# Sigmoids computed as tanh, early table loads and a reordered recurrence in a two-block transformer kernel

## The diff under test

Sigmoids become `0.5 + 0.5*tanh(x/2)`, with the halves folded into VectorE operations that stand there already or into constants that are scaled once. One-column activations request Sqrt right after the exponentials and Exp in level 1. In the levels, the ends and the first score maximum move behind level 1's mask; `ax` and the last turn of T move from their own beats into level 5; scores 2 and 3, their maxima and exponentials move to later beats; the affine step of the normalisation goes from VectorE to ScalarE for three of the four pairs. `lows(12)`, the lower halves of the last input blocks, goes ahead of VectorE's wait for `lora_act`. The core of the diff:

```diff
-SIDE = {"nr": ["scores0"], "ak": ["max0"], "l2": ["exp0", "weights0"],
+SIDE = {"nr": ["scores0"], "l1": ["max0"], "l2": ["exp0", "weights0"],
         "l3": ["turn0", "turned0", "scores1", "max1"], "l4": ["exp1", "weights1"],
-        "l5": ["turn1", "turned1", "scores2", "max2"], "x": ["exp2", "weights2"],
-        "wu": ["turn2", "turned2", "scores3", "max3", "exp3"],
-        "gh": ["weights3"], "s2": ["up", "turn3"], "s3": ["decay", "up_gate", "turned3"],
+        "l5": ["turn1", "turned1", "scores2"], "x": ["max2", "exp2", "weights2"], "wu": ["turn2", "turned2"],
+        "gh": ["scores3", "max3", "exp3"], "s2": ["up", "weights3"], "s3": ["turn3", "decay", "up_gate", "turned3"],
 # TensorE
-                    pe.wait_ge(s["lora_act"], 1)
+                    pe.wait_ge(s["lora_act"], 4)
...
                         bonus(ct)
+                        ax(ct)
+                        for hh in range(2):
+                            pe.wait_ge(s["rk_tm"], 12 * ct + 10 + hh + 1)
+                            turn_t(hh)
...
             def wu(ct):
-                for hh in range(2):
-                    pe.wait_ge(s["rk_tm"], 12 * ct + 10 + hh + 1)
-                    turn_t(hh)
 # ScalarE
-                    actv(GLO[:, :], GLO[:, :], ACT.Sigmoid)
+                    actv(GLO[:, :], GLO[:, :], ACT.Tanh, scale=0.5)
...
-                    actv(W[:, 0, :], bank(0, 1), ACT.Sigmoid, bias=pr("w_decay0", ct))
-                    actv(W[:, 1, :], bank(1, 1), ACT.Sigmoid, bias=pr("w_iclr0", ct)).then_inc(s["rk_sig"], 1)
+                    actv(W[:, 0, :], bank(0, 1), ACT.Tanh, bias=pr("w_decay0", ct), scale=0.5)
+                    actv(W[:, 1, :], bank(1, 1), ACT.Tanh, bias=pr("w_iclr0", ct), scale=0.5).then_inc(s["rk_sig"], 1)
...
                     actv(W[:, 3, :], W[:, 3, :], ACT.Exp).then_inc(s["rk_exp"], 1)
+                    actv(sml[:, 60:61], cs("eps", 0, 1), ACT.Sqrt)
...
                     if l == 1:
                         if ct:
                             var(ct - 1)
+                        actv(sml[:, 60:61], cs("eps", 0, 1), ACT.Exp)
...
-                    elif l < 5:
+                    elif l < LEVELS - 1:
                         copied(ct, l - 1, flat((Vtok, Btok, Ktok)[l - 2][:, :, :]))
+                        if ct and l == 3:
+                            affine(ct - 1)
+                    elif l == LEVELS - 1:
+                        ax(ct)
+                        turned_t(LEVELS)(ct)
...
             def wu(ct):
-                turned_t(LEVELS)(ct)
...
+            def affine(ct):
+                W = Wt[ct % 2]
+                act.wait_ge(s["rk_vs"], 2 * ct + 2)
+                actv(W[:, 1, :], W[:, 1, :], ACT.Identity, bias=pr("ln_x_b", ct),
+                     scale=pr("ln_x_w", ct)).then_inc(s["rk_sd"], 1)
 # VectorE
+            lows(12)
             dve.wait_ge(s["lora_act"], 2)
             link(v.tensor_tensor(lam_n, lam_e[:, 1:2], lam_e[:, 0:1], ALU.subtract))
...
-            lows(12)
+            link(v.tensor_scalar(pr("k_a", 0, 4), pr("k_a", 0, 4), 0.5, None, ALU.mult))
+            v.tensor_scalar(pr("w_decay0", 0, 8), pr("w_decay0", 0, 8), 0.5, None, ALU.mult).then_inc(s["lora_act"], 1)
+            v.tensor_scalar(GLO[:, :], GLO[:, :], 0.5, 0.5, ALU.mult, ALU.add).then_inc(s["lora_act"], 1)
...
-                    link(v.tensor_scalar(W[:, 0, :], W[:, 0, :], -DECAY_SCALE, None, ALU.mult))
+                    link(v.tensor_scalar(W[:, 0, :], W[:, 0, :], -0.5 * DECAY_SCALE, -0.5 * DECAY_SCALE, ALU.mult, ALU.add))
...
-                    link(v.tensor_tensor(W[:, 1, :], W[:, 4, :], W[:, 1, :], ALU.mult))
+                    link(v.scalar_tensor_tensor(out=W[:, 1, :], in0=W[:, 1, :], scalar=1.0, in1=W[:, 4, :],
+                                                op0=ALU.add, op1=ALU.mult))
...
                     masked(AKRK, hh, 1)
-                ends(ct)
...
                     if ct and l == 4:
-                        normed(ct - 1, 2)
+                        normed(ct - 1, 1)
...
-                    if ct and l == 3:
-                        normed(ct - 1, 1)
+                    if l == 1:
+                        ends(ct)
```

More of the change, by code:

```diff
@@ L850, in last_var @@
                     var(ct)
-            main = {"nr": nr, "ak": ak, "x": ax, "wu": wu, "gh": gh, "y1": y1, "y": y, "mu": last_mu, "var": last_var}
+            main = {"nr": nr, "ak": ak, "wu": wu, "gh": gh, "y1": y1, "y": y, "mu": last_mu, "var": last_var}
             main |= {f"l{l}": level(l) for l in range(1, LEVELS)} | {f"s{c}": enter(c) for c in range(2, NCH)}
@@ L1433, in _ @@
             roots(0)
-            main = {"ak": before_mu, "x": ax, "wu": wu, "gh": gh, "mu": last_mu, "var": last_var}
+            main = {"ak": before_mu, "wu": wu, "gh": gh, "mu": last_mu, "var": last_var}
             main |= {f"l{l}": turned_t(l) for l in range(1, LEVELS)}
@@ L2024, in hat @@
                                            in1=by_tok(W[:, 3, :]), op0=ALU.mult, op1=ALU.mult)
-                    v.tensor_tensor(BT[:, :], W[:, 1, :], W[:, 7, :], ALU.mult).then_inc(s["rk_hat"], 1)
+                    v.scalar_tensor_tensor(out=BT[:, :], in0=W[:, 1, :], scalar=0.5, in1=W[:, 7, :], op0=ALU.mult,
+                                           op1=ALU.mult).then_inc(s["rk_hat"], 1)
             def last_in(ct):
@@ L2134, in var @@
             def var(ct):
-                dve.wait_ge(s["rk_sd"], ct + 1)
+                dve.wait_ge(s["rk_sd"], 2 * ct + 1)
                 v.reciprocal(vn, vn).then_inc(s["rk_vr"], 1)
@@ L2141, in normed @@
                 if step == 0:
[L2142 to L2146, removed]
+                    dve.wait_ge(s["rk_vs"], 2 * ct + 1)
+                    v.tensor_tensor(W[:, 1, :], W[:, 1, :], mb[:, 1, :], ALU.mult).then_inc(s["rk_vs"], 1)
                 else:
+                    dve.wait_ge(s["rk_sd"], 2 * ct + 2)
                     v.tensor_tensor(R[:, ct, :], W[:, 1, :], ev[:, ct % 2, 2:S + 2], ALU.mult).then_inc(s["rk_done"], 1)
@@ L2169, in _ @@
                             "decay": decay, "key_norm": key_norm, "roots": key_root, "hat_r": hat_r, "scaled": scaled, "hats": hats, "hat": hat, "ends": last_in, "ends_r": ends_r})
-            for step in range(3):
-                normed(3, step)
+            dve.wait_ge(s["rk_vs"], 7)
+            link(v.tensor_tensor(Wt[1][:, 1, :], Wt[1][:, 1, :], mb[:, 1, :], ALU.mult))
+            link(v.tensor_scalar(Wt[1][:, 1, :], Wt[1][:, 1, :], pr("ln_x_w", 3), pr("ln_x_b", 3), ALU.mult, ALU.add))
+            v.tensor_tensor(R[:, 3, :], Wt[1][:, 1, :], ev[:, 1, 2:S + 2], ALU.mult).then_inc(s["rk_done"], 1)
             dve.wait_ge(s["rk_done"], 4)
```

## What the kernel has to compute

```python
xs = p + (token_shift(p) - p) * mu
r, k, v, w_lo, a_lo, g_lo = split(xs)
decay = exp(-DECAY_SCALE * sigmoid(w_decay0 + tanh(w_lo) @ w_decay_up))
a = sigmoid(w_iclr0 + a_lo @ w_iclr_up)
g = sigmoid(g_lo) @ w_gate_up
kk = k * k_k
kk = kk / max(norm(kk), 1e-12)              # per head
k = k * (1 + (a - 1) * k_a)
# per token: state = state*w + (state @ -kk) (kk*a)^T + v k^T ; y = state @ r
y = y + sum(r * k * r_k) * v
y = ((y - mean) * rsqrt(var + eps)) * ln_x_w + ln_x_b
y = y * g
# attention: softmax(q1 k1) - lam * softmax(q2 k2), lam from exp(dot), exp(dot)
```

## Where the time went without the edit

| | |
|---|---|
| median of three runs | 1767.02 us |
| profiled execution, own time / span | 1766.52 / 1764.7 us |
| TensorE matmuls busy | 1562.9 us, 89% |
| TensorE weight loads busy | 1303.1 us, 74% |
| VectorE busy | 1097.6 us, 62% |
| ScalarE busy | 709.3 us, 40% |
| input blocks, recurrence | until about 178 us, about 178 to 480 us |
| stretch 250 to 300 us: TensorE, VectorE, ScalarE busy | 41.45, 28.62, 14.54 us |
| stretch 250 to 300 us: granted TensorE clock | 0.77 of full speed |

### Profiler output for the unedited kernel

The page is one execution under the profiler, slowest core; times in us unless marked ns, Lnnn a source line. Parts: engine busy times, 40 slices in busy tenths (PEclk is TensorE's granted clock), DMA queues, the critical chain, the costliest instruction groups (busy, mean ns, idle before and its releaser), DMA issues.

```text
span 1764.7 us, 26120 instructions
## 1 busy us (share of the span) xinstructions
PE 1562.9 (89%) x10702; PEld 1303.1 (74%) x10702; DVE 1097.6 (62%) x1661; ACT 709.3 (40%) x1052; POOL 60.4 (3%) x52
## 2 busy tenths in 40 slices
PE   5998778877798999999989989999999989789892
PEld 4887656666576888888876877788789757678882
DVE  6721455655556983764768999544766335667775
ACT  5321342333334433332345322224345336347773
POOL 0000000000000000000000000000000000213221
PEclk9998688898898999999999999999999999679996
DMA  6220000000041222222231222223225202569886
GB/s 234 96 96 0 1 2 2 2 2 2 26 171 68 95 96 95 96 95 96 96 120 48 96 96 79 89 95 132 89 102 167 96 1 95 175 220 363 320 322 222
DMA packets 37828, 189.69 MB, mean 107 GB/s; under 512 B 4304, under 2 KB 4432, under 8 KB 24400
## 3 DMA queue, kind: packets, MB, share of 16 engines
q1 hardware_dynamic: 30672, 167.08, 26.9%
q0 software_dynamic: 4864, 16.78, 2.6%
q10 hardware_dynamic: 2176, 4.19, 0.7%
HBM read 175.46 MB, written 12.58 MB: 107 GB/s over the span
## 4 chain that ended last, share of the span: by engine, by line
PE 67%; DVE 18%; ACT 7%; DMA 5%; issue 3%; POOL 0%; SPq 0%; DVEq 0%; POOLq 0%; ACTq 0%
PE acc L462 17%; PE acc L463 17%; PE acc L464 17%; DMA raw<-wstream 4%; DVE CA L2296 3%; DVE wl L1861 2%; PE acc L697 1%; ACT SC L1313 1%; DVE SC L1922 1%; PE mb L537 1%; PE acc L994 1%; PE mb L562 1%; DVE sml L1925 1%; PE mb L697 1%; PE mb L462 1%
## 5 line engine op out<-in xcount | busy, mean ns | idle before, releaser
L462 PE MATMUL acc<-XH,wh 128*128 128x512 f32 x1008 | 398.7, 396 | 13.4 <-DVE wl L1861 12.5
L464 PE MATMUL acc<-XH,wl 128*128 128x512 f32 x1008 | 393.9, 391 | 0.0
L463 PE MATMUL acc<-XL,wh 128*128 128x512 f32 x1008 | 393.8, 391 | 0.0
L1209 ACT ACTIVATE wh<-raw 128x2048 fp32r<-128x2048 f32 x99 | 189.4, 1915 | 248.8 <-DMA raw<-wstream 248.7
L1861 DVE TENSOR_TENSOR wl<-raw,wh 128x2048 fp32r<-128x2048 f32 x99 | 225.8, 2287 | 53.2 <-ACT wh L1209 50.3
L462 PEld LDWEIGHTS acc<-XH,wh 128*128 128x128 f32 x1008 | 190.2, 189 | 56.5 <-DVE wl L1861 13.8
L463 PEld LDWEIGHTS acc<-XL,wh 128*128 128x128 f32 x1008 | 190.4, 189 | 41.3 <-issue 2.2
L464 PEld LDWEIGHTS acc<-XH,wl 128*128 128x128 f32 x1008 | 190.2, 189 | 40.0
L1230 ACT ACTIVATE ev<-acc 128x512 f32<-128x512 f32 x146 | 85.6, 597 | 216.9 <-PE acc L464 196.4
L1849 DVE TENSOR_TENSOR wl<-raw,wh 128x1024 fp32r<-128x1024 f32 x96 | 117.0, 1222 | 46.3 <-ACT wh L1196 42.6
L1196 ACT ACTIVATE wh<-raw 128x1024 fp32r<-128x1024 f32 x96 | 101.3, 1059 | 34.6 <-DMA raw<-wstream 33.9
(11 more groups left out here) (514 smaller groups left out, 2822.3 us busy)
## 6 DMA issues: line engine op xcount, KB each, us to landing
raw<-wstream SPq DMA_DIRECT2D x99, 1024.0 KB, 4.8
raw<-wstream SPq DMA_DIRECT2D x96, 512.0 KB, 6.2
YG<-YT ACTq DMA_DIRECT2D x8, 512.0 KB, 5.8
XT<-xT SPq DMA_DIRECT2D x2, 1024.0 KB, 9.8
XT<-xT SPq DMA_DIRECT2D x1, 2048.0 KB, 7.9
XD<-HN SPq DMA_DIRECT2D x4, 512.0 KB, 2.6
out<-XTK SPq DMA_DIRECT2D x4, 512.0 KB, 2.6
cst<-consts SPq DMA_DIRECT2D x1, 1230.0 KB, 18.4
```

What stands on the lines that cost most here:

```text
L462: mm(out_, a[0], b[0], start=start, stop=False)
L463: mm(out_, a[0], b[1], start=False, stop=False)
L464: return mm(out_, a[1], b[0], start=False, stop=stop)
L1209: actv(wh[:, n % RING].rearrange("p a b c -> p (a b c)"), raw[:, n % RING, :], ACT.Copy).then_inc(hi_done, 1)
```

## Measured

New time over old: 0.9921, so faster.

| | before | after |
|---|---|---|
| median (runs) | 1769.44 us (6) | 1754.47 us (6, 1753.12 to 1755.82) |
| ratio after/before, 95% interval | | 0.9921 [0.9902, 0.9940] |
| profiled span | 1764.7 us | 1753.9 us |
| VectorE's first scan begins | 181.6 us | 169.5 us |
| first mask of pass 1 begins | 196.0 us | 182.2 us |

A forecast was written before the change was run, and what follows sets the result against it. TensorE, 89% busy, was held in the recurrence by waits for VectorE and ScalarE, so queue order counted. Input 9.5, passes 16 and two loads 2.5 sum to 28 us: 1767 to about 1740 us, range 1725 to 1756.

The forecast's parts named there:

- The input: Input stage: lower halves ahead of VectorE's wait for Exp remove TensorE's 7.56 us wait and some 2 us slower matmuls, 9.5 us.
- Ahead of the first pass: Before the recurrence's first pass: two table loads go where nothing hides them, 2.5 us gained.
- The strongest way to the other side: Tanh outside Exp's table keeps two loads a pass, later maximum costs 5 us a pass more: about 1772 us; slower 0.03.
- The levels: Recurrence levels 1 and 3: moving score maximum and chunk ends from ahead of the masks gains 1.8 and 1.5 us a pass.
- I count 4 us a pass, 16 us in all: Recurrence, four passes: net of the gains in levels, last T and gh against the later fourth maximum's loss.
- Copying the last T ahead of the third Exp should give about 1.3 us: Recurrence, end of the levels: the last T's copy goes before the third Exp, about 1.3 us gained.
- gh some 2.3 us earlier: Recurrence, second half of a pass: with the fourth maximum moved behind gh, gh ends some 2.3 us earlier.
- a loss of 2 to 3 us: Recurrence, behind gh: tanh and scan wait behind the moved fourth maximum and its Exp, losing 2 to 3 us.
- The early Sqrt load: Recurrence: it delays the square that the state chain waits for, giving back the saved Exp load of 1.28 us.

## Afterwards

### Why the direction was right and the size was not

**Main cause of the measured outcome.** The 14 us come from the input stage: moving the lower halves ahead of the wait, and nothing else, took the kernel before from 1767.37 to 1754.64 us, where the whole change measured 1754.47 us. The recurrence as changed adds nothing measurable beside that, since its four passes take 306.2 us against 303.8. It does gain in the levels that invert the triangular matrix, where TensorE's idle time fell from 6.3 to 4.4 us a pass; it loses at least as much where two attention blocks, here called units 2 and 3, were moved. With the second half of each pass in its old order, and all the rest of the change kept, the kernel took 1738.61 us and the passes 288.6 us, partly at a higher granted clock.

**The input: right.** The forecast for the lower halves moved ahead of the wait took TensorE's idle time of 7.56 us and some 2 us of slow matmuls behind it, 9.5 us. By the timelines the next pair of copies of the input stage begins at 142.17 us instead of 154.17; less the 1.5 us by which the copies ahead of the moved line were already earlier, that is 10.5 us. The granted clock shows the second term: 0.67 from 140 to 150 us before, after an idle gap, and 1.00 after, where 1.00 is 2.4 GHz and 0.50 is 1.2 GHz.

**Ahead of the first pass: near.** The forecast counted two table loads, 2.5 us, "where nothing hides them". From the first scan to the first mask the time fell from 14.5 to 12.8 us, 1.7 us. The load for the sigmoid was hidden, though: after the change ScalarE waits there 1.23 us for TensorE's product, about as long as the load took (1.28 us).

**That tanh needs no load beside Exp: right.** The strongest way to the other side was a tanh outside the table that Exp leaves loaded. It didn't come about: in the input the Exp follows the tanh with no load between (134.42 and 134.94 us), and the loads of the input and the recurrence fell from 19 to 10. The Trainium skill states in "ScalarE: Activation LUTs", section "Table sets: the hidden batching unit", that the set of exp holds tanh as well; the trace agrees.

**The levels: right in kind, smaller in the sum.** The forecast counted 1.8 us at level 1 and 1.5 us at level 3 in each pass. The waits fell as it said (1.82 us to none, 2.36 to 0.93 us in pass 2), and from the first mask to level 5 a pass takes 31.2 us instead of 33.4. Of these 3.3 us, 2.1 arrived (by the unrounded starts), nearly all as idle time of TensorE that went (6.3 to 4.4 us a pass). One piece was lost at level 4: it takes 6.2 us where it took 5.5 in passes 2 to 4, because the affine step, now on ScalarE (0.80 us), stands ahead of the copy that unit 1's scores wait for, 1.45 us instead of 0.74 in pass 2.

**The step that failed: "I count 4 us a pass, 16 us in all".** It came to about nothing. Three of its terms were mis-sized: the levels, 1.2 us a pass short, and these two, on the second half of a pass. In it, level 5 gives the last T, the product `ax` and the products `wu` and gh follow, and then the scan for the next pair of heads.

- "Copying the last T ahead of the third Exp should give about 1.3 us", and gh some 2.3 us earlier because unit 3 goes behind it: 3.6 us a pass. Of that 1.6 us arrived (17.8 to 16.2 us from the last sum of level 5 to gh's sum), and not as waiting that went: TensorE's idle time there is 3.9 us before and after, at a granted clock of 0.83 and 0.87. Unit 3's part came out as forecast: with unit 3 alone put back the stretch took 18.7 us, 2.5 us more. So the other part, `ax` and T first, lost 0.9 us (17.8 to 18.7) where 1.3 us were to be gained. The forecast priced what `ax` and the last turn of T gain by going first, and left out what they push back: unit 2's scores. Maximum, Exp and weights hang on these, and the turn of unit 2, the transpose of its weights, stands ahead of gh in TensorE's order, so TensorE waits 3.44 us there. With only that turn moved behind gh, the stretch took 14.1 us and the kernel 1742.36 us. TensorE then still waited 2.36 us a pass ahead of gh, for copies that stand behind unit 2's Exp on ScalarE; its idle time in the stretch was 2.8 us, its granted clock 0.91.
- Unit 3 behind gh: "a loss of 2 to 3 us". From gh's sum to the scan a pass lost 3.0 us (5.4 to 8.4), and from the scan to the next mask another 1.3 us (18.1 to 19.4): 4.3 us. Maximum and Exp stand ahead of the tanh and the scan, the weights ahead of unit 3's turn, which waits 2.71 us, and that turn ahead of the gate's matmul. With only unit 3 put back the two stretches took 5.1 and 18.0 us and the kernel 1744.59 us, although gh's sum then comes 2.5 us later.

The early Sqrt load, which the forecast held to cancel the saved Exp load, is in every kernel measured here except the one with the input line alone; its own share wasn't isolated. With unit 3 put back, the scan to the next mask took 18.0 us against 18.1 before, which fits that the two cancel. The mean granted clock over the four passes is 0.85 before and after, so it doesn't explain why the whole came to nothing; within a pass it differs by stretch, as said above.

That the kernel with the second half of the pass in its old order took 1738.61 us, beside the 1740 us of the forecast, is luck: its levels gained 2.6 us a pass, and another 1.9 us a pass came from the last sum of level 5 to gh's sum, where nothing was moved any more and the granted clock was 1.00 instead of 0.83.

**What stays open.** The recurrence's part without the input's measured 6.7 us better than before, while its profile shows 0.5 us by the end of the recurrence; 3.3 us appear in the expert stage, and no run tells whether the change has a hand in them. How much of what the two units cost is waiting and how much is the clock, and why the clock differs, isn't settled either.

### What to carry to other kernels

When work is moved within an engine's program order, price both sides: what gets ahead, and the chain that hangs on what is pushed back, as far as the next instruction on the same engine that waits for that chain. A side piece of work belongs behind the main work unless its inputs are sure to be there: a turn that waited 3.44 us for its weights held up the main product behind it, and moving it alone was worth 12 us of 1754. Look at the other engines too: after that move TensorE still waited 2.36 us, as copies for the same product stood behind the same unit's Exp on ScalarE. And look first for waits that hold work which doesn't depend on them: one line moved out from behind such a wait gave the whole measured gain.

### What was not expected of the hardware

A stretch of identical program can differ by the granted clock from one kernel to the next. With the input line alone moved, the recurrence is the program of before, and its passes took 306.4 us against 303.8, with level 4 of pass 2 at 7.94 us against 5.53: TensorE's granted clock there was 0.50 from 282 to 285 us, and 1.00 in the same level before, from 295 to 301 us. So a difference of 2 to 3 us over the passes is not evidence. The passes gained 9.1 us with unit 2's turn moved behind gh, 8.9 us with unit 3 put back and 17.6 us with the whole second half in its old order; these lie beyond it, and the medians bear them out (1742.36, 1744.59 and 1738.61 us against 1754.47).

The clock can also differ in the same way in every pass. These 6 us begin some 6 us behind the last sum of level 5 in pass 2, in the kernel before and then in the changed kernel with the second half of each pass in its old order; the figure that is 0.66 and then 1.00 is the granted clock:

```profile
312.00:318.00 6.00, 4.75 (x39) 3.12 (x39) 1.42 (x4) 2.57 (x7) 0.00 (x0) 0.66 0.01 3
```

```profile
287.00:293.00 6.00, 4.44 (x68) 3.28 (x70) 2.21 (x6) 2.75 (x8) 0.00 (x0) 1.00 0.01 3
```

TensorE does 39 matmuls there before and 68 in the other kernel, at about the same busy time. In the 4 us ahead of it TensorE was busy 1.97 us in both kernels (310 to 314 and 285.3 to 289.3 us, granted clock 0.99 and 1.00), so what made the clock fall in one of them isn't shown here. Up to gh's sum, the stretch took 15.9 us in each of the four passes of the second kernel and 17.4 to 18.1 us in those of the kernel before.
